# Encoder layer on eight cores: queries and keys projected by tokens, memory heads inside the attention pipeline, another merge order

### What does this kernel compute?

```python
h = rmsnorm(x, mix_pre)
q, k, v, gu, gv, qm = jnp.split(h @ w_in, splits, axis=-1)
q = apply_axial_rope(rmsnorm(q.reshape(b, s, 8, 64), q_norm), cos, sin)
k = apply_axial_rope(rmsnorm(k.reshape(b, s, 2, 64), k_norm), cos, sin)
br_attn = gqa_blocks(q, k, v) @ w_proj_attn             # softmax over 4096 keys
br_gmlp = gmlp_spatial_gate(gelu(gu), gelu(gv), ...) @ w_proj_gmlp
br_mem = memory_cross_attention(qm, km, vm) @ w_proj_mem # 4 heads, 256 tokens
gates = sigmoid(h @ w_branch_gate + b_branch_gate)
merged = gates[0] * br_attn + gates[1] * br_gmlp + gates[2] * br_mem
x = x + rmsnorm(merged @ w_out, mix_post)
```

### What was edited?

Queries and keys are projected with tokens on partitions. Their sums of squares are taken by ScalarE and a VectorE reduction over 64 channels. The rope swaps halves by reading the other 32 columns. The finished queries and keys go through TensorE transposes. The permuted copies of the query and key weights, the ones matmul and its reciprocals over 512 columns are gone. The order of a tile is q, gv, qm, gm, transposes, attention. The four memory heads are single steps, one ahead of each head pair, in one list of 132 attention steps. The merge takes gMLP, memory, attention in this order. Zeroing of query halves moves to GpSimd, and the copy of memory queries to ScalarE.

```diff
+STEPS = [st for g in range(4) for st in [("m", g, 0, 1)] + [("h", g, kb, 32) for kb in range(32)]]
+BRANCHES = (1, 2, 0)
...
+        for i, (kind, g, kb, n) in enumerate(STEPS):
+            po = (2 * g + (kind == "h")) % 2
+            free = [("pa", 0), ("pa", 1)] + ([("pb", 1 - po)] if 4 <= kb < n - 3 else [])
+            ring, which = min(free, key=lambda r: last.get(r, -1))
+            last[(ring, which)] = i
+            fill(("qk", tb, i), ring, ("exp", tb, i), which)
+            if i >= 2 and STEPS[i - 2][2] == 0:
+                pv_fill(tb, i - 2)     # ends with ("ot", tb, g) for "h", ("mcp", tb, g) for "m"
... ScalarE
+                for b in range(4):
+                    e.activation(out=sg[...], in_=bank("q", tb, b // 2)[:, b % 2, :], func=AF.Square)
+                head_sqrt(("q", tb), 32)
...
+                for i in range(2):
+                    e.activation(out=QB[64:128, :, 256 * i:256 * i + 256]..., in_=tq_of(tb, i)[64:128],
+                                 func=AF.Copy)
+                for i, (kind, g, kb, n) in enumerate(STEPS):
+                    e.activation(out=mx[:, i % 3, :], in_=flat(bank("qk", tb, i)), func=AF.Exp,
+                                 scale=SC_A if kind == "h" else SC_M)
... VectorE
-                for c in range(4):
-                    rope_rec(("q", tb, c))
-                    rope_tab(("q", tb, c), ("q", tb, c), 56, t)
-                    rope_add(("q", tb, c))
+            def rope_sum(x, cos, sin, shape, key):
+                e.tensor_tensor(out=v[0], in0=x, in1=cos..., op=ALU.mult)
+                e.tensor_tensor(out=v[1][:, :, :, 0:32], in0=x[:, :, :, 32:64], in1=sin..., op=ALU.mult)
+                e.tensor_tensor(out=v[1][:, :, :, 32:64], in0=x[:, :, :, 0:32], in1=sin..., op=ALU.mult)
+                e.tensor_tensor(out=mxf[0], in0=mxf[0], in1=mxf[1], op=ALU.add)
+            def query(tb, b):
+                rope_sum(x, ..., [128, 1, 8, 64], ("q", tb, b))
+                e.tensor_tensor(out=qn[:, b, :]..., in0=mxf[0]..., in1=hs[2][:, 8 * b:8 * b + 8]..., op=ALU.mult)
...
+                for g in range(4):
+                    x = g % 2
+                    e.wait_ge(s["pv"], T.at("pv", tb, 33 * g))
+                    e.tensor_copy(out=mbuf[:, :], in_=flat(bank("pv", tb, "m", g)))          # mcp
+                    e.reciprocal(out=mbuf[:, 512:1024], in_=mbuf[:, 512:1024])
+                    e.scalar_tensor_tensor(out=OmT[:, g, :], in0=mbuf[:, 0:512], ..., in1=mbuf[:, 512:1024])
+                    e.wait_ge(s["pv"], T.at("pv", tb, 33 * g + 32))
+                    e.tensor_copy(out=tbuf[x][:, :], in_=flat(bank("pv", tb, "h", g)))       # ot
+                    e.wait_ge(s[f"sga{x}"], T.at(f"sga{x}", tb, g))
+                    e.wait_ge(s[f"sgb{x}"], T.at(f"sgb{x}", tb, g))
+                    e.reciprocal(out=sg[x][:, :], in_=sg[x][:, :])
+                    e.scalar_tensor_tensor(out=OT[0:64, g, :], ...)
+                    e.scalar_tensor_tensor(out=OT[64:128, g, :], ...)                        # on
-                for m in range(4):
-                    e.reciprocal(out=sg[m % 2][:, :], in_=bank("mo", tb, m)[:, 1, :])
-                    e.scalar_tensor_tensor(out=OmT[:, m, :], in0=bank("mo", tb, m)[:, 0, :], ...)
... TensorE
+                for i in range(len(STEPS) + 2):
+                    if i < len(STEPS):
+                        scores(i)
+                    if i >= 2:
+                        sums(i - 2)
+                brT = [[OT, gmT, OmT][r] for r in BRANCHES]
...
+                    if q == 1:
+                        e.wait_ge(s["omt"], T.at("omt", tb, 3))
+                    if q == 2:
+                        e.wait_ge(s["on"], T.at("on", tb, 3))
```

More of the change, by code:

```diff
@@ L94, in down, with pv_fill @@
                     fill(("tr", *key), "pa", ("hT", *key))
+    def pv_fill(tb, i):
+        kind, g, _, _ = STEPS[i]
+        fill(("pv", tb, kind, g), "pb", ("ot", tb, g) if kind == "h" else ("mcp", tb, g), (2 * g + (kind == "h")) % 2)
     for b in range(4):
@@ L105, in psum_plan @@
         t = NA + tb
-        for m in range(4):
-            fill(("qm", tb, m), "pa", ("qmt", tb, m))
+        for i in range(2):
+            fill(("q", tb, i), "pa", ("rp", "q", tb, 2 * i + 1), i)
+        for b in range(4):
+            fill(("gv", tb, b), "pb", ("gelv", tb, b), b % 2)
         if tb == 0:
-            for kind, key, end, which in kv_fills(NA - 1):
+            for kind, key, end, which in kv_fills(NA - 1)[:2]:
                 fill((kind, *key), "pb", end, which)
-        for b in range(4):
-            fill(("gv", tb, b), "pb", ("gelv", tb, b))
-        for c in range(4):
-            fill(("gm", tb, c), "pa", ("gb", tb, c))
-        for c in range(4):
[L116 to L128, removed]
+        for m in range(2):
+            fill(("qm", tb, m), "pb", ("qmt", tb, m), m)
+        if tb == 0:
+            for kind, key, end, which in kv_fills(NA - 1)[2:]:
+                fill((kind, *key), "pb", end, which)
+        for c in range(4):
+            fill(("gm", tb, c), "pb", ("gb", tb, c), c % 2)
+        for i in range(2):
+            fill(("tq", tb, i), "pa", ("qb", tb, i), i)
+        last = {}
+        for i, (kind, g, kb, n) in enumerate(STEPS):
[6 more added lines that the diff above has]
+                pv_fill(tb, i - 2)
+        turn["pb"] = 0
         for q in range(24):
@@ L273, in build_pass @@
     cols_d = din("cols", [128, 64])
-    rows_d = din("rows", [1, 4096])
+    rows_d = din("rows", [1, 4096 + 256])
     wsT_d = din("wsT", [128, 512])
@@ L302, in build_pass @@
         sg = [sb(f"sg{i}", [128, 512], F32) for i in range(2)]
-        cs = [sb(f"cs{i}", [128, 2, 512], F32) for i in range(2)]
+        mbuf = sb("mbuf", [128, D], F32)
+        cs = [sb(f"cs{i}", [128, 4, 128], F32) for i in range(2)]
+        gqk = sb("gqk", [128, 2, 128], F32)
+        hs = [sb(f"hs{i}", [128, 32], F32) for i in range(3)]
         gpost0 = sb("gpost0", [128, D], F32)
@@ L524, in sp @@
                 load_rope(t, tb * TT)
[L525 to L529, removed]
+                load_mix(tb, "gm", 0, gu16[0])
+                two_branches(tb, 0)
                 for hp in range(4):
@@ L536, in sp @@
                                 ).then_inc(s[f"sgb{n % 2}"], T.up(f"sgb{n % 2}", tb, hp, by=16))
-                for g in range(2, 6):
-                    load_mix(tb, "bg", g, bg16[g])
-                    load_mix(tb, "pr", g, pr16[g])
+                two_branches(tb, 2)
+                two_branches(tb, 4)
                 for i in range(2):
@@ L627, in pool @@
                 load_wd(1, c)
+            for tb in range(1, NB):
+                zero_queries(tb)
         def act(e):
@@ L664, in silu, with head_sqrt, keys_sq @@
                     behind(j)
[L666 to L674, removed]
+            def head_sqrt(key, n):
+                e.wait_ge(s["hsum"], T.at("hsum", *key))
+                e.activation(out=hs[1][:, 0:n], in_=hs[0][:, 0:n], func=AF.Sqrt, bias=EPS, scale=1.0 / 64.0
+                             ).then_inc(s["hrt"], T.up("hrt", *key))
+            def keys_sq(t):
+                e.wait_ge(s["kv"], T.at("kv", t))
+                if t:
+                    e.wait_ge(s["tk"], T.at("tk", t - 1))
+                e.activation(out=mxf[2].rearrange("p (b n) -> p b n", b=4), in_=kv_of(t)[:, :, 0:128], func=AF.Square
+                             ).then_inc(s["rsq"], T.up("rsq", "k", t))
             def square_ahead(t, b):
@@ L697, in behind @@
                     if t and j == 5:
[L698 to L703, removed]
+                        keys_sq(t - 1)
+                    if t and j == 7:
+                        head_sqrt(("k", t - 1), 8)
+                    if j == 7:
                         sqrt_ahead(t + 1)
@@ L736, in act @@
                 for b in range(4):
-                    n = tb * 4 + b
+                    if b % 2 == 0:
+                        e.wait_ge(s["q"], T.at("q", tb, b // 2))
+                    if b >= 2:
+                        e.wait_ge(s["hred"], T.at("hred", tb, b - 2))
+                    else:
+                        e.wait_ge(s["at"], T.at("at", t - 1, NJ - 2 + b))
+                    e.activation(out=sg[b][:, :] if b < 2 else sg[b - 2][:, :], in_=bank("q", tb, b // 2)[:, b % 2, :],
+                                 func=AF.Square).then_inc(s["rsq"], T.up("rsq", "q", tb, b))
@@ L738, in act @@
+                head_sqrt(("q", tb), 32)
+                for b in range(4):
                     e.wait_ge(s["gv"], T.at("gv", tb, b))
                     if b >= 2:
[L740 to L745, removed]
+                        e.wait_ge(s["xres"], T.at("xres", "dn", t - 1, b))
+                    e.activation(out=gelv_of(b), in_=bank("gv", tb, b)[:, 0, :], func=AF.Gelu_apprx_tanh
@@ L754, in act @@
+                for m in range(2):
+                    e.wait_ge(s["qm"], T.at("qm", tb, m))
```

(196 more changed lines are left out.)

312 lines of the change are left out of this document (157 added, 155 removed).

### What does the profiler show before the change?

How to read it: one execution, slowest core, us unless ns; L and a number is a source line. 1 busy time by engine, 2 the same in 40 slices (tenths; PEclk the granted TensorE clock), 3 DMA queues, 4 the chain that set the end, 5 groups by cost and what they waited for, 6 DMA issues and landing times.

```text
span 3011.1 us, 33937 instructions; the slowest of 8 cores (2989.9 to 3011.1 us)
## 1 busy us (share of the span) xinstructions
PE 2520.5 (84%) x11735; PEld 1117.0 (37%) x11960; DVE 1047.6 (35%) x1284; ACT 1120.2 (37%) x1589; POOL 67.0 (2%) x136
## 2 busy tenths in 40 slices
PE   5688898999999996667889597889498989498978
PEld 2344444444444442222344132344132344132444
DVE  2132323343342434314423514423513433413432
ACT  2022223232332323565222396222396221397221
POOL 1101000000000000110000000000000000000000
PEclk8899999999999998889999799999799999799999
DMA  9849677755455442990333100333100332100331
GB/s 208 147 127 197 140 189 148 173 156 133 147 125 156 137 121 98 121 145 29 126 121 118 56 8 8 126 131 128 56 8 8 126 125 100 70 8 8 126 112 56
DMA packets 77059, 325.33 MB, mean 108 GB/s; under 512 B 9216, under 2 KB 9344, under 8 KB 68096
## 3 DMA queue, kind: packets, MB, share of 16 engines
q1 hardware_dynamic: 63136, 245.43, 23.7%
q0 software_dynamic: 13760, 77.73, 17.7%
HBM read 368.35 MB, written 56.62 MB: 141 GB/s over the span
## 4 chain that ended last, share of the span: by engine, by line
PE 60%; DMA 12%; ACT 11%; issue 9%; DVE 8%; SPq 0%; ACTq 0%; DVEq 0%; POOL 0%; POOLq 0%
PE pa L1142 26%; PE pb L1154 12%; ACT mx L779 8%; DMA wun<-wu 3%; PE pb L1322 3%; PE pa L1322 3%; PE pa L1268 2%; DMA sg<-tbuf 2%; DMA x1s<-xr 2%; PE pb L1325 1%; PE pa L1325 1%; DMA wd<-wd 1%; DMA xr<-xin 1%; PE pb L1290 1%; DMA gpost<-rows 1%
## 5 line engine op out<-in xcount | busy, mean ns | idle before, releaser
L1142 PE MATMUL pa<-hT,wun 128*128 128x512 bf16 x4005 | 900.3, 384 | 69.2 <-DMA wun<-wu 45.1
L1142 PEld LDWEIGHTS pa<-hT,wun 128*128 128x128 bf16 x4096 | 401.5, 99 | 557.7 <-issue 95.1
L1154 PE MATMUL pb<-wd,AT 128*128 128x512 bf16 x2072 | 463.3, 383 | 6.8 <-DMA wd<-wd 3.9
L662 ACT ACTIVATE sg<-pa 128x512 f32<-128x512 f32 x264 | 157.2, 597 | 700.6 <-PE pa L1142 700.3
L852 DVE TENSOR_TENSOR AT<-sg,pa 128x512 bf16<-128x512 f32 x264 | 180.6, 685 | 681.6 <-ACT sg L662 680.9
L779 ACT ACTIVATE mx<-pa 128x1024 bf16<-128x1024 f32 x352 | 369.4, 1184 | 21.7 <-PE pa L1282 20.8
L1154 PEld LDWEIGHTS pb<-wd,AT 128*128 128x128 bf16 x2112 | 206.9, 99 | 250.6 <-issue 13.1
L1290 PE MATMUL pb<-mx,VA 128*128 128x512 bf16 x497 | 191.7, 386 | 22.5 <-ACT mx L779 21.9
L779 ACT ACTIVATE mx<-pb 128x1024 bf16<-128x1024 f32 x160 | 189.6, 1185 | 26.0 <-PE pb L1282 26.0
L1292 PE MATMUL pb<-mx,VB 128*128 128x512 bf16 x507 | 195.0, 385 | 1.3
L633 ACT ACTIVATE junk<-pb 128x1024 bf16<-128x1024 f32 x64 | 65.4, 1022 | 343.9 <-PE pb L1154 280.1
(11 more groups left out here) (146 smaller groups left out, 2279.5 us busy)
## 6 DMA issues: line engine op xcount, KB each, us to landing
wun<-wg1h SPq DMA_DIRECT2D x62, 512.0 KB, 4.4
wun<-wu1h SPq DMA_DIRECT2D x62, 512.0 KB, 5.3
wun<-bgh SPq DMA_DIRECT2D x24, 1024.0 KB, 4.8
wun<-wg2h SPq DMA_DIRECT2D x44, 512.0 KB, 3.7
wun<-wu2h SPq DMA_DIRECT2D x44, 512.0 KB, 4.5
xr<-xin SPq DMA_DIRECT2D x32, 512.0 KB, 4.9
wun<-wg POOLq DMA_DIRECT2D x26, 512.0 KB, 12.5
wun<-wu POOLq DMA_DIRECT2D x26, 512.0 KB, 14.6
```

The costliest lines, as they stand in the source:

```text
L662: e.activation(out=sg[j % 2][:, :], in_=p[:, 0, :], func=AF.Silu).then_inc(s["silu"], T.up("silu", t, j))
L1142: i = e.matmul(p[:, a, :], lhsT=weights(key, 8)[:, k, c * 128:(c + 1) * 128], rhs=hT[:, k, :], start=(k == 0), stop=(k == 7))
L1154: i = e.matmul(p[:, a, :], lhsT=AT[:, j, b * 128:(b + 1) * 128], rhs=wd[:, j, a * 512:(a + 1) * 512], start=(j == 0), stop=(j == NJ - 1))
```

### How fast was the old version?

| | |
|---|---|
| time, median of 3 runs | 3063.29 us (3017.39 to 3164.22) |
| profiled execution: its own time | 3012.66 us |
| profiled execution: span of the slowest core | 3011.1 us |
| TensorE (PE) busy | 2520.5 us, 84% |
| ScalarE (ACT) busy | 1120.2 us, 37% |
| VectorE (DVE) busy | 1047.6 us, 35% |
| GpSimd (POOL) busy | 67.0 us, 2% |
| chain that ended last | PE 60%, DMA 12%, ACT 11%, issue 9%, DVE 8% |
| mean granted TensorE clock, slowest core | 0.929 |

### What did the forecast say?

TensorE and weight transfers bound the first eight tiles, a ScalarE-VectorE chain tile 1 ahead of attention. 4 x (42 + 17 - 25) = 136, less 45, plus 10: about 100 us off 3012.7, so 2912, stated as 2920, range 2855 to 2990.

### Faster or slower?

Change in run time: -3.7%.

The changed kernel took 0.963 of the time of the kernel before (95% interval 0.951 to 0.975): 118.6 us less in the profiled executions, 2894.07 us against 3012.66. The plain medians, 3186.09 us (4 runs, 2894.07 to 3253.85) against 3040.34 us (4 runs), can't be set side by side, because several of the executions ran with one or both dies at a lower clock, and the ratio leaves those out.

A forecast was written before the change was run, and what follows sets the result against it.

The forecast's parts named there:

- the stretch ahead of attention: Tile 1, first gv group to first exponential: a ScalarE and VectorE chain shortened from 87 to 45 us, 42 saved a tile.
- The main cost: Attention: VectorE copies memory sums out only after normalising the previous pair, stalling TensorE at key block 4; 25 us a tile.
- two exponentials: Attention: ScalarE's assumed stock when TensorE stops at key block 4, leaving it a loss of 6.5 us, three times a tile.
- Behind attention: Last sums to merge, 26.9 us before: some 21 us go, less four added steps at 0.97 us each, 17 saved a tile.
- the added steps: Attention: four memory steps added to the 128, at 0.97 us each, taken off the saving behind attention.
- tile 0 11 us longer: Tile 0: 45 us set against its gain, about 30 from TensorE waiting for the copied sums and 15 from late keys.
- keys that come late: Tile 0: late keys add 15 us.
- The first eight tiles: First eight tiles, bound by TensorE and weight transfers: the change only thins the key work, 10 us off.

### Why was the prediction right, and where its sizes were off?

The forecast was 2920 us, 2855 to 2990, faster by over 2% with a chance of 0.83. The kernel came out at 2894 us in its profiled execution, 0.963 of the kernel before. For each of the tiles 1 to 3 the forecast had 34 us, and they gave 34.7, 33.8 and 34.7. That they agree so closely is luck: 7 us too little gain was taken ahead of attention, and 6.5 us too little loss from there on (8 us, measured 14.5).

**The main cause of the gain** is the stretch ahead of attention. In tile 1 it fell from 91.2 to 42.2 us, 49.0 a tile. The forecast took 87 to 45, 42 saved: right in kind, 7 us small, half of it because the stretch starts 4 us earlier than was counted back from the first group of the gMLP value half. With attention, memory attention and merge order put back to those of the kernel before, and the rest left changed, the kernel took 0.930 of the time before. The 49 us come in three parts. Putting the queries last again, in their new form, gave back 12.8 us: that is the order. From first query matmul to first exponential the new form alone took 27.0 us instead of 48.8, which is 21.8: one reciprocal over 32 columns (0.35 us) stands in place of four over 512 (3.35 us each), and the squares of the blocks no longer alternate with them; no run separated the two. The other 14.4 us lie between the start of the tile and the query matmuls (28.0 against 42.4). There ScalarE in the kernel before loaded two function tables for each of the four blocks of the value half, one for the gelu and one for the root:

```profile
1645.50 1.28 ACT L745 ACT_TABLE_LOAD   x1 [11.15 <-PE pb L1247]
1646.80 0.60 ACT L745 ACTIVATE sg<-pb 128x512 f32<-128x512 f32 x1
1647.48 0.63 ACT L749 ACTIVATE junk<-sg 128x512 bf16<-128x512 f32 x1
...
1648.28 1.28 ACT L752 ACT_TABLE_LOAD   x1
1649.58 0.20 ACT L752 ACTIVATE sd<-st 128x1 f32<-128x1 f32 x1
1649.80 1.28 ACT L745 ACT_TABLE_LOAD   x1
```

That is 4.30 us a block, of which the two loads are 2.57 and the gelu 0.60. The changed kernel takes all gelus, then all squares, then one root; in the whole stretch ahead of attention it loads 4 tables where the kernel before loaded 11. No run isolated this part; the memory query copies left VectorE in the same stretch. The Trainium skill, "ScalarE: Activation LUTs", What ACT_TABLE_LOAD costs, gives about 1.28 us for the load and 1.38 us for the drain, at each switch to another set. This trace agrees with the load (1.28 us) and shows no such drain: the load at 1648.28 starts 0.07 us after the end of the instruction ahead of it (the read of the sum of squares, 1648.02 to 1648.21), and the root starts 0.02 us after the load's end.

**The main cost** was forecast in its mechanism and came out larger. VectorE copied the sums of the next memory head only after it had normalised the finished pair, and TensorE wanted that bank for scores at key block 4. The forecast had the copy end 11.4 us after the pair's sums and ScalarE losing 6.5 us, with the clock 25 us a tile. Measured: the copy ended 10.4 us after them (the DMA took 2.3 us, not 3.5), ScalarE stood 7.9 us each time, three times a tile, and the matmuls behind a gap took 0.43 us instead of 0.22. ScalarE lost more than the forecast had, though the copy came sooner, because its stock lasted 0.9 us and not two exponentials (TensorE stopped at 1696.1, ScalarE at 1696.96), and because the first scores behind the gap took another 1.2 us. With the copy moved ahead of the wait, attention of tile 1 fell from 154.2 to 125.8 us, and the kernel took 0.9225 of the time of the kernel before: 28.4 us a tile is the price. On the matmuls, the Trainium skill, "TensorE: Matmul & The Clock Gate", Part 1, tells that an idle array is granted 1.2 GHz and 2.4 GHz only after sustained activity; this trace agrees, with 0.43 us for 512 columns behind the gap of 7.6 us and 0.22 us before it.

**Behind attention** the forecast took 21 us off, less 3.9 for the added steps, and this term was too large. It counted two merge steps as newly run under the last normalisation. In the kernel before two had run there already, under the last memory head's:

```profile
1869.16 2.66 PE L1322 MATMUL pa<-hT,wun 128*128 128x512 bf16 x8
...
1872.52 1.89 PE L1322 MATMUL pa<-hT,wun 128*128 128x512 bf16 x8
...
1875.63 1.89 PE L1322 MATMUL pb<-hT,wun 128*128 128x512 bf16 x8 [0.35 <-DVE AT L1041]
```

So from the last copy of sums to the third merge step 26.9 us became 9.3, which is 17.6 saved, and the third step itself, behind 4.3 us of idle TensorE, took 4.3 us instead of 2.6: 15.9 us in all. The merge order alone put back cost 5.3 us of that. With the stall gone, 132 steps took 125.8 us where 128 had taken 123.9, so the added steps cost 1.9 net. That is a balance of two things. In the kernel before the scores of the next pair stood behind the last sums of the finished one, and ScalarE stood 1.32 us at each of three changes of pair:

```profile
1756.20 0.38 PE L1280 MATMUL pa<-AT,KT 128*128 128x512 bf16 x1
...
1756.95 1.02 ACT L779 ACTIVATE mx<-pa 128x1024 bf16<-128x1024 f32 x1 [1.32 <-PE pa L1282]
```

In one list of steps this wait is gone: with memory and merge put back but the list kept, the 128 steps took 120.5 us. Against that the four memory steps cost 5.3.

**Where a term was off.** The prediction had tile 0 11 us longer; it took 499.1 us in both kernels. The wait of TensorE for the memory copy was there, 35.4 us at its longest. But the transfer of the sums that it hung on, among the weight conversions of that time, took 30.1 us where the same one had taken 47.0, and attention and merge of tile 0 grew by 25.4 us (234.6 to 260.0) where the forecast had 38. The wait was shorter on all eight cores (27.6 to 30.9 us against 39.9 to 48.8); that this is the cause fits, and was not tested by itself. Against tile 1, tile 0 lost 11.6 us more in attention than before, where the forecast had 30, and gave 25.0 us less ahead of it (24.0 against 49.0), where the forecast had 15 for keys that come late: two misses that partly cancel. The first eight tiles gave 15.4 us, not 10; over the eight cores the mean end fell from 1127.3 to 1108.9 us. Fewer key matmuls and 5.2 MB less on the software queue (77.73 to 72.49 MB) are both candidates, and no run separated them.

**What the outcome hides.** The forecast had the memory steps and the merge order bring 17 us a tile and cost 25, a loss of 8. It was larger: attention and merge of tile 1 took 208.7 us before, 223.2 changed, 204.6 with attention, memory and merge put back but the steps kept in one list, and 194.6 with the full change and the one copy moved. So this half of the change costs 14.5 us a tile against the kernel before, 18.6 against the kernel without it. Once a copy of 1.24 us stands elsewhere it brings 14.1 and 10.0.

### What carries over to other kernels?

When one engine empties several PSUM banks in program order, a copy that another engine waits for must not stand behind that engine's own wait for a DMA: copy first, normalise later. Before taking a stage into a pipeline, write down when each bank is wanted and when the engine that frees it gets there. And a chain of small steps across engines ahead of a pipeline is worth attacking twice, by making it shorter (36 us a tile here) and by starting it earlier, under matmuls that don't need it (13 us). Last, a pipeline of two or three steps that empties between groups pays at each change of group (1.32 us here); one list of steps across the groups takes that away.

### What did the runs show of the hardware that was not expected?

A gap of 7.6 us in TensorE's work cost more than its length: behind it the first 512-column matmuls took 0.43 us each, and ScalarE, which had stood 7.9 us, stood another 1.4 us in two short waits before it was busy without a break again. A 256 KB copy from one half of SBUF's partitions to the other, in two transfers, took 2.3 to 3.5 us when the queues were quiet and 30 to 47 us when they were full of weight conversions (DMA share 0.92 to 1.07), so a short transfer inside a dependent chain has two quite different prices in one kernel.
